# Where the activations start in SBUF: odd lines of 64 bytes for what TensorE multiplies, even ones for its weights

**Trace summary.** How to read it: one execution, slowest core, us unless ns; L and a number is a source line. 1 busy time by engine, 2 the same in 40 slices (tenths; PEclk the granted TensorE clock), 3 DMA queues, 4 the chain that set the end, 5 groups by cost and what they waited for, 6 DMA issues and landing times.

```text
span 2706.1 us, 48367 instructions
## 1 busy us (share of the span) xinstructions
PE 2629.0 (97%) x17788; PEld 2182.0 (81%) x17788; DVE 1809.7 (67%) x2624; ACT 1272.7 (47%) x1787; POOL 146.0 (5%) x148
## 2 busy tenths in 40 slices
PE   5799999999999999999999999999999999999998
PEld 0466667788888888888888888888888888888887
DVE  0455556558777777655567777778688888886554
ACT  1343443445555555444433356554455555554443
POOL 1001112310000000001000000000100000000000
PEclk8799999999999999999999999999999999999999
DMA  9877776354555555555555544445555555555553
GB/s 400 326 306 291 299 302 234 118 186 162 185 185 185 185 186 185 194 209 201 210 182 182 184 169 155 166 176 186 186 187 187 188 193 192 186 186 204 206 197 137
DMA packets 84243, 554.82 MB, mean 205 GB/s; under 512 B 8496, under 2 KB 8624, under 8 KB 19888
## 3 DMA queue, kind: packets, MB, share of 16 engines
q1 hardware_dynamic: 83424, 550.21, 55.4%
q10 hardware_dynamic: 720, 3.21, 0.3%
HBM read 551.29 MB, written 2.10 MB: 204 GB/s over the span
## 4 chain that ended last, share of the span: by engine, by line
PE 87%; issue 4%; DVE 4%; DMA 4%; ACT 1%; DVEq 0%; SPq 0%; POOL 0%; ACTq 0%; POOLq 0%
PE bank L572 39%; PE bank L573 20%; PE banks L572 14%; PE banks L573 7%; DMA raw<-in_stream_dram 4%; PE bank L619 2%; DVE wlo L1628 1%; DVE yb L2286 0%; DVE yb L2289 0%; PE banks L774 0%; PE banks L1011 0%; PE banks L1113 0%; PE banks L1133 0%; PE banks L1122 0%; DVE ft L2292 0%
## 5 line engine op out<-in xcount | busy, mean ns | idle before, releaser
L1628 DVE TENSOR_TENSOR wlo<-raw,whi 128x1024 fp32r<-128x1024 f32 x846 | 1028.9, 1225 | 206.7 <-ACT whi L1180 201.8
L572 PE MATMUL bank<-act,whi 128*128 128x512 f32 x3056 | 1095.6, 401 | 1.2 <-DVE x L2007 1.2
L1180 ACT ACTIVATE whi<-raw 128x1024 fp32r<-128x1024 f32 x846 | 877.4, 1051 | 392.3 <-PE bank L573 311.2
L573 PE MATMUL bank<-act,wlo 128*128 128x256 f32 x3056 | 855.9, 280 | 0.0
L572 PEld LDWEIGHTS bank<-act,whi 128*128 128x128 f32 x3056 | 573.1, 188 | 158.8 <-issue 20.5
L572 PE MATMUL banks<-act,whi 128*128 128x512 f32 x1664 | 591.7, 398 | 6.0 <-DVE act L1678 6.0
L573 PEld LDWEIGHTS bank<-act,wlo 128*128 128x128 f32 x3056 | 577.0, 189 | 1.2 <-issue 1.0
L572 PE MATMUL bank<-ff,whi 128*128 128x512 f32 x1408 | 493.2, 393 | 1.2 <-DVE wlo L1628 1.2
L573 PE MATMUL banks<-act,wlo 128*128 128x256 f32 x1664 | 469.0, 282 | 0.0
L573 PE MATMUL bank<-ff,wlo 128*128 128x256 f32 x1408 | 392.9, 279 | 0.0
L572 PEld LDWEIGHTS banks<-act,whi 128*128 128x128 f32 x1664 | 315.0, 189 | 80.8 <-issue 6.7
(11 more groups left out here) (272 smaller groups left out, 1871.1 us busy)
## 6 DMA issues: line engine op xcount, KB each, us to landing
raw<-in_stream_dram SPq DMA_DIRECT2D x519, 1024.0 KB, 4.8
x<-in_x_dram SPq DMA_DIRECT2D x1, 2048.0 KB, 14.1
lora_w<-in_lora_dram SPq DMA_DIRECT2D x1, 1536.0 KB, 12.0
pool_w<-in_pool_w_dram ACTq DMA_DIRECT2D x1, 1024.0 KB, 7.0
out_dram<-x SPq DMA_DIRECT2D x2, 512.0 KB, 2.8
out_dram<-x ACTq DMA_DIRECT2D x2, 512.0 KB, 3.0
catt<-in_att_dram ACTq DMA_DIRECT2D x1, 576.0 KB, 3.3
par<-in_params_dram SPq DMA_DIRECT2D x1, 541.5 KB, 3.8
```

The costliest lines, as they stand in the source:

```text
L572: nc.tensor.matmul(tile_bank(t), wh, flat(pair[:, kt]), start=starts and n == 0, stop=False)
L573: mm = nc.tensor.matmul(small_half(t), wl, pair[:, kt, 0], start=False, stop=stops and last)
L1180: nc.scalar.activation(whi[:, k % RING], raw[:, r % RING, 8 * (k % 2):8 * (k % 2) + 8], ACT.Copy)\
L1628: nc.vector.tensor_tensor(wlo[:, k % RING], raw[:, r % RING, 8 * (k % 2):8 * (k % 2) + 8], whi[:, k % RING].bitcast(F32), ALU.subtract).th ...
```

**Starting point.**

- median of 3 runs: 2,703.25 us (2,697.1 to 2,708.29)
- the profiled execution: 2,707.91 us, its span 2,706.1 us
- mean granted TensorE clock: 0.985
- PE busy: 2,629.0 us, 97%
- PE weight loads busy: 2,182.0 us, 81%
- VectorE busy: 1,809.7 us, 67%
- ScalarE busy: 1,272.7 us, 47%
- DMA: 554.82 MB, 205 GB/s

**Reference program.**

```python
h = _rmsnorm(x, norm1_g[l]) * (1.0 + sc1) + sh1
p = h @ w_in[l]
...
mix = jnp.concatenate([y_rwkv, y_pool], axis=-1) @ w_out[l]
x = x + gt1 * mix
h = _rmsnorm(x, norm2_g[l]) * (1.0 + sc2) + sh2
x = x + gt2 * _conv_ffn(h, w_up[l], conv_w[l], conv_b[l], w_down[l])   # 2048 -> 2*5632, 5632 -> 2048
...
z = u @ w_in[l]                                       # second block
...
h = h + (g_a * y_a + g_b * y_b) @ w_mix_out[l]
up = centred_dwconv3(u2 @ ffn_w_up[l], ffn_conv_w[l]) + ffn_conv_b[l]
h = h + (jax.nn.silu(a) * gv) @ ffn_w_down[l]
```

**Patch.** A tensor of 64 bytes is put between the weights and `act2`, which moves `act2` and everything behind it by 64 bytes. `base`, from which `ff2`, `gated2`, `ya2` and `oa2` are placed in multiples of 128 bytes, is rounded up to 64 bytes past a multiple of 128 instead of to a multiple of 32. No instruction is added, removed or reordered.

```diff
         raw = sb("raw", [P, RING, KT, P])
         whi = sb("whi", [P, RING, KT // 2, P], F32R)
         wlo = sb("wlo", [P, RING, KT // 2, P], F32R)
+        sb("line", [P, 16])
         act2 = sb("act2", [P, KT, 2, T], F32R)
...
-        base = -(-nc.sbuf_base // 32) * 32
+        base = -(-(nc.sbuf_base - 64) // 128) * 128 + 64
         end = nc.sbuf_usable_end
```

**Effect.** Slower: a run takes 0.72% more time than it did.

The kernel takes 2,721.31 us after the change (median of 6 runs, 2,715.34 to 2,727.45) against 2,698.53 us before (median of 6, 2,695.44 to 2,708.29): a ratio of 1.0072, 95% interval 1.0054 to 1.009. It is slower by about 23 us. The profiled execution has a span of 2,721.9 us against 2,706.1 us, 15.8 us more, with the granted clock at 0.986 against 0.985.

The account below looks back on a forecast made before the run. TensorE was taken to bound the kernel, busy for 2,629.0 of 2,706.1 us. From 2,703 us, 5 us saved by the start of ff2 and nothing from act2 gave 2,698 us, likely 2,640 to 2,722.

Parts of the forecast that it names:

- some 25 to 31 ns of a pair: In the split matmuls, 512 plus 256 columns: time above the columns' own 320 ns, growing with the columns as operand stalls would.
- Nothing from act2: In the products over act2: the new start address was expected to change no time.
- The ragged start of ff2: In the second down-projection's pairs over ff2: a whole-line start was to take 349.0 to 345.4 ns over 1,408 pairs, 5 us saved.
- The way to slower: In the products over act2: 4,720 pairs lose 3.6 ns each by the new start, plus 17 us, 2,720 us; slower had chance 0.18.
- The ways to faster: In all pairs: line parity decides the stalls; half gone gives 2,600 us, a quarter 2,650; over 0.5% faster had chance 0.33.
- odd against even: In the pairs: line parity of activations against weights as cause of stalls; doubted, since both run over many lines of both parities.

**Why the prediction was wrong.**

**The main cause.** The forecast was 2,698 us, practically no change; the kernel took 2,721.31 us, 22.8 us more than before. Its large products, pairs of a matmul of 512 and one of 256 columns, run at one of a few fixed paces, and the changed placement leaves every long stretch at a slow one, 353.3 ns for a pair, in both of its profiles. The kernel before was profiled three times. Its down-projections (over `ff2`) ran at 350.0 ns and its second up-projection (over `act2`) at 346.7 in all three, the first up-projection at 346.7 in the profile with a span of 2,694.7 us and at 353.3 in the two of 2,706 us. Against the 2,694.7 us, the changed kernel's first profile, 2,721.9 us, is 27.2 us longer: 9.0 and 9.4 us in the two up-projections and 2.3 us in each down-projection, 23.0 us of it; the rest is spread over the other stages, none with more than 1.8 us. Against the first profile of before it is 15.8 us, without the first up-projection. The medians differ by 22.8 us, between the two. How often the untraced runs of before had the first up-projection fast is not known. That the placement makes the difference is shown, since nothing else was changed; why it leads to the slow pace is not.

**TensorE bounds the kernel, and some 25 to 31 ns of a pair are above the columns' own time: right.** From the start times they are 26.7 to 33.3 ns above the 320 ns of the columns. The pair lengths that were forecast from counts in windows, 345.4, 349.0 and 351.5, were 346.7, 350.0 and 353.3 in truth. That they grow with the columns holds only in part: in the second up-projection of before a 256-column matmul was followed after 116 to 117 ns, not after the 110 that was read from rounded starts, so the excess was 17 ns on 512 columns and 10 on 256.

**"Nothing from act2": this step failed.** The prediction saw that the stream over `act2` is both the fastest and the slowest of the rows with the same addresses, and concluded that addresses do not matter for it. The observation was right and the conclusion did not follow. Two exact lengths with the same addresses mean that a stage can be in one of two paces, so a change can push it from one to the other. The second up-projection went to the slow one and lost 9.3 us. The starts in nanoseconds, which repeat with a period of three pairs, tell two paces from noise; the counts in windows do not.

**The ragged start of ff2 costs 5 us: wrong in sign.** The prediction expected to gain this by starting `ff2` on a whole line. That took its pair from 350.0 to 353.3 ns, 4.6 us lost over both down-projections. With whole lines and the weights' own parity it was 351.1. In the kernel before the ragged start was better than either; but with `act2` alone moved, the same ragged start gave 346.7 ns in one down-projection and 353.3 in the other, so the length does not belong to that start.

**The way to slower, 17 us from act2: near the measured 22.8 us by luck.** It put 3.6 ns on all 4,720 pairs over `act2`. What happened was 6.67 ns on the 1,408 or 2,816 pairs of one or both up-projections, plus 3.33 ns on the 1,408 over `ff2`.

**The ways to faster, 2,600 and 2,650 us.** They took half or a quarter of the excess to go. The paces seen in these runs lie 6.67 ns a pair apart at most; over all 6,640 pairs that would be 44 us, an estimate from these lengths.

**That odd against even is what costs: only part of it.** With `act2` alone moved to an odd line the kernel took 2,721.1 us, with `ff2` and its neighbours alone 2,714.9, with everything odd 2,713.9, with everything even 2,710.9, against 2,698.6 in the same series. All four are slower, and in the profiles of all four, one each, the second up-projection is at 353.3 ns, though `act2` kept its place against the weights in three of them. So the loss follows any of these moves, not the odd line alone. When a small product was put ahead of each tile of the up-projections, the kernel before went to 353.3 ns in 157 of 158 stretches, and the changed one showed 348.9 in 57 of 158, in each stage behind the same of the added products in all rounds of the loop but the first; the two spans then lay 1.5 us apart, in one execution each. So placement does not set the pace by itself. The runs fit that it decides together with how a stream begins; what of the beginning counts, none of them shows.

**What stays open.** No run shows which part of the chip makes the paces. That weights and activations shifted together kept the paces of the long stretches, and shifted against each other did not, points to TensorE's two reads meeting; it is not shown. Nor is it ruled out that the place where VectorE and ScalarE write `ff2` during the up-projections has a part in it. The Trainium skill (TensorE: Matmul & The Clock Gate, "Step-by-step: what each phase is for") says that the weight load has a read port of its own and takes nothing from the running matmul. This case has no run without weight loads, so it can't settle that.

The Trainium skill (TensorE: Matmul & The Clock Gate, "Wait — 56ns, not 53.3ns?") gives about 2.5 ns above the columns for each of a row of back-to-back matmuls at the higher clock, by which an estimate for a pair is 325 ns. The shortest steady pair in these runs is 346.7 ns with the granted clock at 1.00, and here the measurement decides. Every matmul here comes with a weight load of its own (17,788 of each in the kernel before), so the runs do not test that figure by itself.

**What to carry to other kernels.**

When a stream of equal matmuls takes different but exact times in different stages, treat it as a choice of paces, not as a property of one operand's address: compare start-to-start times in nanoseconds and look for a repeating pattern. Judge a placement by several profiled executions, stage by stage; here one stage alone moved by 8 to 9 us, about 0.3% of the time, in the same program. And a tuned kernel may stand on a lucky placement: the changed placement and four others of the same instructions were all slower, by 0.5 to 0.7%.

**What the runs showed of the hardware that was not expected.**

- Steady pairs of float32r matmuls with 512 and 256 moving columns took 346.7, 348.9, 350.0, 351.1 or 353.3 ns, with the granted clock at 1.00, and stayed at one of them for hundreds of matmuls (at 348.9 for 16 pairs at a time). Three pairs take 1,040, 1,046.7, 1,053.3 or 1,060 ns, two at 350.0 take 700 ns. The steps of three pairs are 6.67 ns, the time of 16 columns at 2.4 GHz, which are 64 bytes of float32.
- A stage changed its pace when only tensors that it does not multiply were moved: with `ff2` and its neighbours moved, the second up-projection over an unmoved `act2` ran at 353.3 ns in the one profile taken, against 346.7 in all three profiles of the kernel before.
- With a product of 8 to 56 columns put ahead of each tile, the pace of the changed kernel went back and forth between 353.3 and 348.9 ns in a fixed order: 348.9 behind 24 and 40 columns in the first up-projection and behind 8 in the second, in 19 of 20 rounds.
- Two more profiles of the kernel before gave every long stretch after the first up-projection the same pace as in the first. The first up-projection took 499.4, 499.0 and 490.7 us in the three.
